# A hybrid attention and recurrence layer on eight cores: four rope tiles go from the projections into the attention steps, and the steps of recurrence, modulation and output are placed anew

## What was changed

Six rope tiles, both k tiles among them, now come ahead of the k/v tiles; the other four have their matmuls at attention steps 0, 1, 4 and 7 and their VectorE and GpSimd work two steps behind. A fourth pair of rope buffers lies in RD. The first scores wait for six rope sums, score unit 38 (the first to read the second half of q) for ten. The recurrence steps are counted from new bases (8, 33, 47, before 24 with steps of 20 between groups) with new offsets. The modulation blocks move to other steps, VectorE takes each one step behind TensorE, and blocks 6 and 7 change buffers; their weights are requested at other steps (block 6 ahead of attention, blocks 9 and 10 both after block 7 is used). Norm and transpose come one step earlier, and the first two tiles of the output projection move from steps 77 and 83 to 80 and 85.

```diff
@@ -34,8 +34,16 @@
-MOD_BUF = [0, 1, 2, 3, 4, 5, 6, 7, 5, 6, 7, 5]
+MOD_BUF = [0, 1, 2, 3, 4, 5, 7, 6, 5, 6, 7, 5]
 MODW_USE = [1, 1, 1, 1, 1, 1, 1, 1, 2, 2, 2, 3]
+
+ROPE = [(0, 0), (1, 0)] + [(0, jj) for jj in range(1, 5)] + [(1, jj) for jj in range(1, 5)]
+ROPE_BUF = [0, 1, 2, 0, 1, 2, 3, 2, 3, 2]
+RP_AT = {0: 6, 1: 7, 4: 8, 7: 9}
+RP_DVE = {t + 2: j for t, j in RP_AT.items()}
+NORM_OFF = 6
+MIXT_OFF = 12
+MIXC_OFF = 14
@@ -55,26 +63,23 @@
 PV_AT = {LAST[m // 2] + 2 + 4 * (m % 2) + c: (m, c) for m in range(16) for c in range(4)}
-NORM_AT = {LAST[m // 2] + 7 + 4 * (m % 2): m for m in range(16)}
-MIXT_AT = {LAST[i] + 13: i for i in range(8)}
-MIXC_AT = {LAST[i] + 14: i for i in range(8)}
-NSTEP = NU + 15
-
-
-LRU_AT = {"lx0": -24, "lx1": -22, "edges": -20, "conv0": -19, "tap0": -17, "tap1": -15, "tap2": -13, "xcb": -12,
-          "gate0": 0, "gate1": 2, "a0": 4, "a1": 5, "gate2": 5, "a2": 6, "gate3": 7, "sqrt": 9, "ux": 10, "u": 12, "scan0": 14, "scan1": 16, "sum": 17}
+NORM_AT = {LAST[m // 2] + NORM_OFF + 4 * (m % 2): m for m in range(16)}
+MIXT_AT = {LAST[i] + MIXT_OFF: i for i in range(8)}
+MIXC_AT = {LAST[i] + MIXC_OFF: i for i in range(8)}
+NSTEP = NU + MIXC_OFF + 1
+
+
+BASE = {1: 8, 2: 33, 3: 47}
+LRU_AT = {'lx0': -21, 'lx1': -21, 'edges': -22, 'conv0': -22, 'tap0': -15, 'tap1': -14, 'tap2': -11, 'xcb': -20, 'gate0': 1, 'gate1': 1, 'a0': 4, 'a1': 7, 'gate2': 4, 'a2': 7, 'gate3': 9, 'sqrt': 12, 'ux': 10, 'u': 10, 'scan0': 14, 'scan1': 15, 'sum': 15}
 STEPS = [[] for _ in range(NSTEP)]
...
     for _c in range(1 if _off >= 0 else 2, 4):
-        STEPS[20 * (_c - 1) + 4 + _off].append((_what, _c))
-
-MOD_AT = {2: 4, 4: 5, 20: 6, 26: 7, 34: 8, 40: 9, 48: 10, 54: 11}
-
-PRE = [("lx", n) for n in range(4)] + [("rp", j) for j in range(5)] + [("kv", t) for t in range(8)] + [("gate", n) for n in range(8)]
-for _m in range(8):
-    PRE.append(("lg", _m))
-    if _m < 5:
-        PRE.append(("rp", 5 + _m))
+        STEPS[BASE[_c] + _off].append((_what, _c))
+
+MOD_AT = {5: 4, 10: 5, 18: 6, 27: 7, 38: 8, 43: 9, 48: 10, 55: 11}
+MOD_DVE = {t + 1: n for t, n in MOD_AT.items()}
+
+PRE = [("lx", n) for n in range(4)] + [("rp", j) for j in range(6)] + [("kv", t) for t in range(8)] + [("gate", n) for n in range(8)] + [("lg", m) for m in range(8)]
@@ -83,6 +88,8 @@
             GEN.append(("lx", 2 * _c + int(_what[2])))
+    if _t in RP_AT:
+        GEN.append(("rp", RP_AT[_t]))
     if _t in MOD_AT:
@@ -201,8 +208,8 @@
         KVS = [carve(XB, 48320 + 1024 * t, 1024, F32) for t in range(8)]
-        RPC = [carve(XB, 56512 + 4096 * i, 2048, F32) for i in range(2)] + [carve(XA, 28672, 2048, F32)]
-        RPS = [carve(XB, 58560 + 4096 * i, 2048, F32) for i in range(2)] + [carve(XA, 30720, 2048, F32)]
+        RPC = [carve(XB, 56512 + 4096 * i, 2048, F32) for i in range(2)] + [carve(XA, 28672, 2048, F32), RD[:, 6, :].bitcast(F32)]
+        RPS = [carve(XB, 58560 + 4096 * i, 2048, F32) for i in range(2)] + [carve(XA, 30720, 2048, F32), RD[:, 7, :].bitcast(F32)]
         PT = [carve(XB, 56512 + 1024 * i, 1024, BF16) for i in range(8)] + [carve(XA, 59904 + 1024 * i, 1024, BF16) for i in range(2)]
@@ -321,7 +328,7 @@
-            th, jj = j // 5, j % 5
+            th, jj = ROPE[j]
             b = BANK[("rp", j)]
@@ -350,6 +357,8 @@
                 pe.wait_ge(p_ok, k - 2)
+            if k == 38:
+                pe.wait_ge(rp_out, 10)
             m, col, slot, ctx = UNITS[k]
@@ -427,7 +436,7 @@
             pe.wait_ge(d_wq, 16)
-            for j in range(5):
+            for j in range(6):
                 pe_rp(pe, j)
@@ -440,13 +449,11 @@
                 pe_lg(pe, m)
-                if m < 5:
-                    pe_rp(pe, 5 + m)
...
             pe.wait_ge(glg_ok, 8)
-            pe.wait_ge(rp_out, 10)
+            pe.wait_ge(rp_out, 6)
             pe.wait_ge(silub_ok, 8)
@@ -458,26 +465,28 @@
                     pe_PV(pe, *PV_AT[t])
+                if t in MIXT_AT:
+                    pe_mixT(pe, MIXT_AT[t])
                 for what, c in STEPS[t]:
...
                         pe_lx(pe, c, int(what[2]))
+                if t in RP_AT:
+                    pe_rp(pe, RP_AT[t])
                 if t in MOD_AT:
...
                         pe_gemv(pe, MOD_AT[t], BANK[("mod", MOD_AT[t])])
-                if t in MIXT_AT:
-                    pe_mixT(pe, MIXT_AT[t])
-                if t == NU + 1:
+                if t == 80:
                     pe.wait_ge(d_wout, 16)
...
                     pe_out(pe, 0)
-                if t == NU + 7:
+                if t == 85:
                     pe.wait_ge(mixa_ok, 15)
@@ -644,14 +653,14 @@
             act.activation(out=sinks[:], in_=sinks[:], func=AF.Exp).then_inc(sinke_ok, 1)
-            act.wait_ge(rp_out, 10)
+            act.wait_ge(rp_out, 6)
             for t in range(NSTEP):
...
                     act_mixc(act, MIXC_AT[t])
-                if t == NU + 4:
+                if t == 85:
                     act_sq(act, 0)
@@ -747,12 +756,16 @@
         def dve_rope(dve, j):
-            th = j // 5
+            th = ROPE[j][0]
             b = BANK[("rp", j)]
             dve.wait_ge(rp_mm, j + 1)
-            if j >= 3:
-                dve.wait_ge(rp_out, j - 2)
-            m = j % 3
+            if 3 <= j < 6 or j >= 8:
+                dve.wait_ge(rp_out, j - (2 if j < 6 else 1))
+            if j == 6:
+                dve.wait_ge(gemc_ok, 4)
+            if j == 7:
+                dve.wait_ge(rp_out, 6)
+            m = ROPE_BUF[j]
             dve.stream_shuffle(out=RPS[m], in_=bank(b), mask=[(lane + 16) % 32 for lane in range(32)]).then_inc(rp_rd, 1)
@@ -857,18 +870,13 @@
                 dve_conv(dve, 0, n)
-            for j in range(1, 5):
+            for j in range(1, 6):
                 dve_rope(dve, j)
...
                 dve_conv(dve, 1, n)
-            dve_rope(dve, 5)
-            dve_rope(dve, 6)
             dve_lru(dve, 0, 4)
-            dve_rope(dve, 7)
-            dve_rope(dve, 8)
             dve_lru(dve, 0, 5)
-            dve_rope(dve, 9)
             dve_lru(dve, 0, 6)
@@ -877,14 +885,16 @@
                     dve_norm(dve, NORM_AT[t])
-                if t == NU + 8:
+                if t == 89:
                     dve.wait_ge(modadd, 8)
...
                     dve_x1(dve, 0)
-                if t in MOD_AT:
-                    if MOD_AT[t] == 4:
+                if t in RP_DVE:
+                    dve_rope(dve, RP_DVE[t])
+                if t in MOD_DVE:
+                    if MOD_DVE[t] == 4:
                         dve.wait_ge(d_gb, 32)
-                    dve_mod(dve, MOD_AT[t], BANK[("mod", MOD_AT[t])])
+                    dve_mod(dve, MOD_DVE[t], BANK[("mod", MOD_DVE[t])])
                 for what, c in STEPS[t]:
@@ -998,8 +1008,10 @@
             pool_conv0(pool, 1)
-            for j in range(10):
+            for j in range(6):
                 pool_rope(pool, j)
+            pool.wait_ge(d_kvo, 64)
+            pool_modw(pool, 6)
             pool_sum(pool, 0)
@@ -1010,32 +1022,30 @@
                         pool_sum(pool, c)
-                if t == 0:
-
+                if t in RP_DVE:
+                    pool_rope(pool, RP_DVE[t])
+                if t == 9:
                     pool.wait_ge(rp_out, 10)
-                    pool_modw(pool, 6)
-                    pool.wait_ge(d_kvo, 64)
                     pool_modw(pool, 7)
-                if t == 5:
                     pool.wait_ge(gemv_ok, 2)
...
                     pool.dma_start(out=wout.rearrange("p k n -> p (k n)"), in_=wout_d).then_inc(d_wout, 16)
-                if t == 21:
-                    pool.wait_ge(gemv_ok, 3)
+                if t == 16:
+                    pool.wait_ge(gemv_ok, 4)
                     pool_modw(pool, 9)
-                if t == 27:
+                if t == 18:
                     pool.wait_ge(gemv_ok, 4)
                     pool_modw(pool, 10)
-                if t == 35:
+                if t == 33:
                     pool.wait_ge(gemv_ok, 5)
                     pool_modw(pool, 11)
-                if t == 41:
+                if t == 45:
                     pool.wait_ge(gemv_ok, 6)
                     pool_wup(pool, 0)
-                if t == 55:
+                if t == 58:
                     pool.wait_ge(gemv_ok, 8)
```

## The program it belongs to

```python
h = rmsnorm(x, g_pre_mix) * (1.0 + scale1) + shift1
q, k, v, lx, lg = split(h @ w_in)                     # 512, 128, 128, 512, 512 columns
attn = windowed or context attention(rope_2d(q), rope_2d(k), v, cached k and v, sink)
xc = centred_conv(lx, conv_w, conv_b)                 # 4 taps
a_f, u_f = rglru_coeffs(xc, ...); a_b, u_b = rglru_coeffs(xc, ...)
lru = (lru_scan(a_f, u_f, h0_f) + lru_scan(a_b, u_b, h0_b, reverse=True)) * gelu(lg)
mix = concatenate([attn, lru]) @ w_out
x = x + gate1 * rmsnorm(mix, g_post_mix)
h2 = rmsnorm(x, g_pre_mlp) * (1.0 + scale2) + shift2
f = square(relu(h2 @ w_up)) @ w_down                  # 4096 wide
x = x + gate2 * rmsnorm(f, g_post_mlp)
# shift, scale and gate are six parts of silu(c) @ mod_w + mod_b, loaded in 12 blocks of 512 columns
```

## Baseline

| | before |
|---|---|
| time, median of 3 (lowest to highest) | 495.01 us (494.81 to 495.36) |
| profiled execution: span of the slowest core | 493.5 us |
| spans of the 8 cores | 488.7 to 493.5 us |
| TensorE matmuls busy | 397.8 us (81%) |
| VectorE busy | 219.3 us (44%) |
| ScalarE busy | 214.1 us (43%) |
| GpSimd busy | 80.5 us (16%) |
| mean granted TensorE clock, slowest core | 0.908 |

### Profiler output for the unedited kernel

How to read it: one execution, slowest core, us unless ns; L and a number is a source line. 1 busy time by engine, 2 the same in 40 slices (tenths; PEclk the granted TensorE clock), 3 DMA queues, 4 the chain that set the end, 5 groups by cost and what they waited for, 6 DMA issues and landing times.

```text
span 493.5 us, 6799 instructions; the slowest of 8 cores (488.7 to 493.5 us)
## 1 busy us (share of the span) xinstructions
PE 397.8 (81%) x2315; PEld 197.2 (40%) x2315; DVE 219.3 (44%) x304; ACT 214.1 (43%) x404; POOL 80.5 (16%) x76
## 2 busy tenths in 40 slices
PE   0231599988657587686988999999998999999995
PEld 0221547333224243343453644444443444444442
DVE  0320429997865863833877533334442101222222
ACT  4720323865877969743875433333331110011111
POOL 0240017795405121040001001010000000000000
PEclk9975599999859658659999999999999999999999
DMA  7999999800699995432999900999902022222121
GB/s 183 315 154 171 163 194 170 182 1 2 102 167 178 239 198 101 86 59 48 298 198 220 184 21 0 157 161 166 195 6 85 1 85 86 86 86 83 47 84 43
DMA packets 14097, 61.76 MB, mean 125 GB/s; under 512 B 2384, under 2 KB 4976, under 8 KB 9456
## 3 DMA queue, kind: packets, MB, share of 16 engines
q0 software_dynamic: 5728, 35.88, 44.0%
q1 hardware_dynamic: 8336, 25.45, 15.8%
HBM read 87.75 MB, written 9.45 MB: 197 GB/s over the span
## 4 chain that ended last, share of the span: by engine, by line
PE 67%; DMA 10%; ACT 9%; issue 6%; DVE 4%; POOL 3%; SPq 0%; ACTq 0%; DVEq 0%; POOLq 0%
PE ps L531 22%; PE ps L516 22%; DMA XB<-mod_w_p 6%; PE ps L319 6%; DMA RF<-x_p 3%; PE ps L394 3%; PE ps L357 2%; PE ps L363 1%; PE ps L377 1%; PE ps L435 1%; ACT RF L542 1%; PE ps L275 1%; ACT XB L569 1%; PE ps L314 1%; PE ps L347 1%
## 5 line engine op out<-in xcount | busy, mean ns | idle before, releaser
L531 PE MATMUL ps<-XB,XA 128*128 128x512 bf16 x512 | 110.7, 379 | 1.9 <-DVE XA L908 1.9
L531 PEld LDWEIGHTS ps<-XB,XA 128*128 128x128 bf16 x512 | 50.0, 98 | 62.5 <-issue 2.4
L908 DVE TENSOR_TENSOR XA<-STG 128x512 bf16<-128x512 f32 x64 | 44.2, 692 | 64.5 <-ACT STG L691 64.5
L691 ACT ACTIVATE STG<-ps 128x512 f32<-128x512 f32 x64 | 38.1, 598 | 69.5 <-PE ps L516 68.7
L516 PE MATMUL ps<-RC,RD 128*128 128x512 bf16 x256 | 55.6, 379 | 0.0
L319 PE MATMUL ps<-RC,XA 128*128 128x512 bf16 x208 | 46.1, 379 | 4.7 <-ACT XB L643 1.8
L918 DVE SCALAR_TENSOR_TENSOR STG<-ps,stat,RF 128x1024 f32<-128x1024 f32 x7 | 9.0, 1284 | 83.5 <-ACT stat L715 83.5
L711 ACT ACTIVATE STG<-ps 128x1024 bf16<-128x1024 f32 x7 | 7.2, 1025 | 87.9 <-PE ps L531 87.9
L357 PE MATMUL ps<-XA,XB 64*128 64x512 bf16 x76 | 19.3, 502 | 24.1 <-ACT RF L542 15.4
L516 PEld LDWEIGHTS ps<-RC,RD 128*128 128x128 bf16 x256 | 25.1, 98 | 30.2
L319 PEld LDWEIGHTS ps<-RC,XA 128*128 128x128 bf16 x208 | 20.0, 98 | 29.3 <-issue 6.3
(11 more groups left out here) (184 smaller groups left out, 595.8 us busy)
## 6 DMA issues: line engine op xcount, KB each, us to landing
XB<-w_down_p POOLq DMA_DIRECT2D x8, 1024.0 KB, 22.2
XB<-mod_w_p POOLq DMA_DIRECT2D x6, 1024.0 KB, 20.9
XA<-mod_w_p POOLq DMA_DIRECT2D x5, 1024.0 KB, 19.6
RD<-w_up_p POOLq DMA_DIRECT2D x4, 1024.0 KB, 18.0
STG<-x_scratch SPq DMA_DIRECT2D x8, 512.0 KB, 3.3
y<-STG SPq DMA_DIRECT2D x7, 512.0 KB, 2.6
STG<-x_p SPq DMA_DIRECT2D x1, 2048.0 KB, 11.1
RF<-x_p SPq DMA_DIRECT2D x1, 2048.0 KB, 17.2
```

The costliest lines, as they stand in the source:

```text
L531: ins = pe.matmul(PS[t % 4][:, hf * 512:(hf + 1) * 512], lhsT=actT[:, c, t * 128:(t + 1) * 128], rhs=wdn[:, c, hf * 512:(hf + 1) * 512], s ...
L691: act.activation(out=RL[n % 4], in_=bank(n % 4 if n < 12 else n % 8), func=AF.Relu).then_inc(f_relu, 1)
L908: dve.tensor_tensor(out=actT[:, c, th * 512:th * 512 + 512], in0=rl, in1=rl, op=ALU.mult).then_inc(f_act, 1)
```

## Measured

New time over old: 1.0082, so slower.

The changed kernel took 499.54 us (median of 4, 497.06 to 499.98), the kernel before 494.91 us (median of 4, 493.85 to 495.36): the ratio is 1.0082, 95% interval 1.0056 to 1.0107. It is slower by 4.6 us; 489.3 us had been forecast. The profiled execution of the changed kernel is its fastest one, of 497.06 us. In some executions of any kernel the cores of a die ran at a lower granted clock and the kernel took longer; all times and ratios leave these out. Each ratio of an experiment is to executions of the kernel before taken beside it, whose medians were 495.5 us (experiments 1 to 4), 495.8 us (5 to 7) and 496.7 us (8 and 9).

A forecast was written before the change was run, and what follows sets the result against it. Two stretches were taken to matter: the projections' end on TensorE, and attention, where scores wait for ScalarE's exponentials. 495.0 - 7.7 (first scores earlier) + 3 (attention) - 1 (output projection) = 489.3 us, likely 484.5 to 494.5.

The forecast's parts named there:

- TensorE through with the projections near 105 us, no more bank wait: End of projections: four rope tiles leave, 7.0 us together, and the 1.82 us wait for a Gelu to free a bank goes.
- First scores near 108 us, 7.7 us earlier: Start of attention: Gelus end by 107 to 109 us, GpSimd's rope work is done, so first scores gain 7.7 us.
- The added matmuls fall mostly into idle time: Attention: 7 us of added TensorE work mostly fills idle time while scores wait 15.4 us for exponentials into RF.
- attention gives back 3 us: Attention loses 3 us where a rope or modulation matmul sits between two scores.
- 1 us from the output projection: Output projection placed three steps later lets the last products with V and norms run first, gaining 1 us.
- Late modulation weights, the named way to the other side: Attention: weight blocks 9 and 10 land late, TensorE stands some 6 us, 496.5 us in all; chance of slower 0.10.

The follow-up runs named there:

- experiments 1 to 4: Changed kernel, old steps: 501.39 us; kernel before, new steps: 496.26; changed kernel, two rope tiles' matmuls before scores: 500.02; changed kernel, norms and transposes one step later: 502.40.
- 5 to 7: Changed kernel, one matmul of eight in moved tiles: 500.48 us; two moved tiles wholly ahead of scores: 497.87; plus the other two at steps 20, 28: 508.27.
- 8 and 9: Kernel before with new steps and four extra unread matmul tiles: at steps 0, 1, 4, 7, 502.33 us; at steps 20, 24, 28, 31, 497.00 us.

## Review

### Why the prediction was wrong

The main cause: the four moved rope tiles were put into the first eight attention steps, where TensorE had next to no idle time to give, so their matmuls came on top. The projections gained 5.5 us by their leaving; attention, from the first score to the up projection, grew by 8.0 us (145.4 to 153.4 us). It is the tiles and not the new steps: with the new steps alone attention took 145.5 us, with the rope tiles moved and the steps left as they were 154.6 us. And their matmuls alone come near to it: four tiles of the same size whose results nothing reads, put into the same steps of a kernel whose rope tiles all stay with the projections, and with no VectorE or GpSimd work, lengthened attention by 6.1 us; at steps 20 to 31 the same four lengthened it by 0.7 us.

The busy times from the first exponential to the eleventh, ten steps on core 5, show it: first the kernel with the new steps and no moved tile, then the changed kernel, then the kernel before.

```profile
113.22:119.37 6.15, 5.01 (x28) 1.61 (x26) 5.47 (x6) 5.35 (x10) 1.76 (x1) 1.00 0.01 3
```

```profile
110.04:124.22 14.18, 13.85 (x59) 5.02 (x57) 8.21 (x15) 5.59 (x12) 10.70 (x7) 0.83 0.01 2
```

```profile
113.31:128.71 15.40, 12.74 (x64) 4.77 (x63) 12.11 (x15) 11.32 (x19) 7.82 (x7) 1.00 0.35 63
```

The columns are window, length, busy time of TensorE, its weight loads, VectorE, ScalarE and GpSimd, then the granted clock. In the first ScalarE is busy for 5.35 of 6.15 us and TensorE idle for 1.1 us, and four tiles take 7. In the second TensorE is busy for 13.85 of 14.18 us. The kernel before was no faster in these steps, as it had other tiles there. The new placement moved those to later steps: by itself it made these ten steps 9.2 us shorter on core 5, the whole way to the last exponential 4.0 us longer and the part behind it 4.0 us shorter. The rope tiles then used up the room in the first ten steps.

TensorE's waits for exponentials in the kernel before, from the first score to the eleventh exponential on the slowest core (115.7 to 131.5 us), are a single one:

```profile
PE ps L357 <- ACT XA L542: 1.7, 1, 1.7
```

The tiles' work on VectorE and GpSimd is a second limit close behind. With one matmul of eight left in each moved tile the ten steps still took 13.1 us on core 5, with TensorE busy for 9.19 of them; with two of the four tiles done ahead of the first scores, VectorE and GpSimd work included, they took 13.7 us, with TensorE busy for 9.40, and attention 153.6 us. How the 8.0 us divide between matmuls and this chain is not shown.

- **TensorE through with the projections near 105 us, no more bank wait: right.** The eight `lg` tiles ended at 105.5 us on the slowest core.
- **First scores near 108 us, 7.7 us earlier: too much.** It was 5.5 us (51.9 to 46.4 us from the first `lx` matmul, mean of the cores). On the mean of the cores the scores did start at 107.9 us, but before it was 113.3 us there, and I had counted from the 115.69 us of the one slowest core. The scores no longer wait for GpSimd but for eight Gelus that run from 105.17 to 109.20 on the core now slowest; I had allowed 107 to 109 us as their end and taken the middle.
- **"The added matmuls fall mostly into idle time", attention gives back 3 us: this is the step that failed.** It gave back 8.0 us. The waits for exponentials, 15.4 us in all, were real, but a sum over 100 us says nothing of the place, and these lie elsewhere: the first exponential into RF is the eleventh, at 131.57 us on the slowest core, so none of the 15.4 us falls into the first ten steps; in these TensorE waited 1.7 us for an exponential. The first steps hold little but exponentials on ScalarE once the other work has left them, about 0.55 us each; a tile of 1.73 us doesn't fit between two of them.
- **The clock was left out.** TensorE now pauses 4.5 us for the Gelus ahead of the first scores; it paused 1.9 us before. The granted clock then fell to its lower level, 1.2 of 2.4 GHz, for the first 5.5 us of attention on core 5 (before it stayed at 2.4 GHz there), and the first two rope tiles took 5.46 us, where two of the tiles whose results nothing reads took 3.62 us at the same place at full clock. These 1.8 us and the 6.1 us of the matmuls themselves make 7.9 of the 8.0 us; that is an estimate, and no run had the pause taken away alone. In all four kernels with the pause of 4.5 us every core was at the lower clock for part of the first 8 us of attention; in the three with moved tiles in place of the pause no core was. With a pause of 1.9 to 2.1 us it went either way: no core in the kernel before, five of eight in the kernel with the new steps alone. The Trainium skill, "TensorE: Matmul & The Clock Gate", Part 1, says that the lower clock is the default state and activity releases it, and that back-to-back matmuls of 512 columns start 426.7 ns apart then and 215.7 ns otherwise. The trace agrees on these two figures, with weight loads of such a tile 0.43 us apart on the slowest core (at 112.20 and 112.63) and 1.73 us for eight matmuls elsewhere.
- **1 us from the output projection: it was 4.0 us, but not as a gain.** From the last exponential to the up projection it is 43.8 before and 39.8 after, while with the new steps alone the exponentials took 4.0 us longer. That kernel took 496.26 us against 495.5, ratio 1.0013 (0.9983 to 1.0043): the new placement is neutral as a whole.
- **Late modulation weights, the named way to the other side: did not happen.** TensorE waited for no modulation weights in attention. With the buffers turned otherwise such a wait did appear, of 7.7 us, in a kernel of 508.27 us.

That removing matmuls would repair it also proved wrong: with one matmul of eight left in each moved tile attention took 155.3 us, not 146 to 148. The tiles' chain over VectorE and GpSimd still held the last of them up for 2.2 us, and the half clock lasted 7 us longer.

The profiled spans grew by 2.5 us on average (491.1 to 493.6), which is what 8.0 - 5.5 makes, and the timed medians by 4.6. Part of the difference is the choice of executions. Over its four executions the changed kernel's cores took 494.4 us on average and its slowest core 497.5 us; three sets of 13 to 18 executions of the kernel before, taken beside the experiments, gave 490.8 to 492.2 us and 494.2 to 495.4 us. So the mean of the cores grew by 2.2 to 3.6 us and the slowest core by 2.1 to 3.3 us, and the four executions beside which the 4.6 us were measured (494.91 us) were faster than these sets (medians of 495.5 to 496.7 us). Why the stretch ahead of the projections varies from one execution and core to the next stays open.

### What to carry to other kernels

Read the idle time of the engine that is to take moved work at the steps where it is to stand, not over the stage: in the kernel before, on core 5, TensorE was busy for 73.28 of the 102.16 us of attention's steps (72%), but for 12.74 of the first 15.40 us (83%), and for 7.69 of the first 8.35 us (92%). Where the change also moves other work, read it in a kernel that has these moves already. Work moved behind a barrier is gained only if the other engines' work behind it is longer than its own there; the same tile cost 1.5 us or 0.2 us by its step, the latter with some help of the clock. A shortened lead that leaves TensorE waiting ahead of a dense stretch can cost it the clock in that stretch.

### What the runs showed of the hardware

Where less work stood on TensorE other matmuls were slower, and where more stood they were faster. With 28 matmuls left out of the first steps the modulation blocks ran in 3.38 and 3.60 us instead of 1.89 us, and TensorE's busy time at half clock rose from 42 to 52 us. With 32 matmuls added at steps where it waited for others, its time at half clock fell from 55 to 34 us and they cost 0.7 us. The amount of work is not all of it: with every matmul in place, and only norms and transposes one step later, the time at half clock was 70 us instead of 61. I had counted a matmul at a fixed price; in a stage with waits its price depends on what stands around it.
